# Decoder trunk on eight cores: squares of 36 of 48 norms added on VectorE ahead of the ones matmul

### Which function is being tuned?

```python
def rms_norm(x, g):
    xf = x.astype(jnp.float32)
    y = xf * lax.rsqrt(jnp.mean(xf * xf, axis=-1, keepdims=True) + RMS_EPS)
    return (y * g.astype(jnp.float32)).astype(x.dtype)

# trunk_layer, for x (n, L, 1024)
    h = rms_norm(x, g_pre1) * (1 + sc1) + sh1
    proj = jnp.einsum('bld,de->ble', h, w_in)
    ...
    mixed = jnp.einsum('bld,de->ble', g_conv * y_conv + g_attn * y_attn, w_o)
    x = x + ga1 * rms_norm(mixed, g_post1)
    h2 = rms_norm(x, g_pre2) * (1 + sc2) + sh2
    ff = jnp.einsum('blf,fd->bld', jnp.square(jax.nn.relu(jnp.einsum('bld,df->blf', h2, w_ff1))), w_ff2)
    x = x + ga2 * rms_norm(ff, g_post2)
```

### What was edited?

In 36 norms (all but `pre2` of even tiles and `post1` of odd ones) VectorE adds the squares of chunks 0 to 3 and of 4 to 7, each by three additions in a chain (the last writes bf16 over its own square), and only the two sums go through the matmul with ones. A new step `sum` stands in the list where `ssq` stood. For the very first norm the eight squares get places of their own. The normalised temporaries lose their offset of 128 columns. The product of the bias table with the mask of the sample block (`Esn`, made once at the start) is gone; instead the probabilities of that block are multiplied by the table and then by the mask.

```diff
     return [first + i * (n_units - first) // n_fills for i in range(n_fills)]
 
 
+def added(which, t):
+
+    return (which, t % 2) not in (("pre2", 0), ("post1", 1))
+
+
+def statistic(which, t, l, c):
+    if not added(which, t):
+        return [("ssq", which, t, l, c)]
+    out = [("sum", which, t, l, c)] if c % 4 else []
+    return out + ([("ssq", which, t, l, c)] if c % 4 == 3 else [])
+
+
 def pre_fills(t, l, pre):
     f = [[] for _ in range(13)]
     for i in range(4):
         a, b = 2 * i, 2 * i + 1
         f[i] += [("sq", pre, t, l, a), ("sq", pre, t, l, b)]
-        f[i + 1] += [("ssq", pre, t, l, a), ("ssq", pre, t, l, b)]
+        f[i + 1] += statistic(pre, t, l, a) + statistic(pre, t, l, b)
         f[6 + i] += [("xr", pre, t, l, a), ("xr", pre, t, l, b)]
         f[7 + i] += [("hh", pre, t, l, a), ("hh", pre, t, l, b)]
     f[5] += [("rstd", pre, t, l)]
...
 def post_fills(t, l, post, lag, nxt):
     n = 8 if nxt is None else 12 + lag
     f = [[] for _ in range(n)]
-    f[0] += [("ssq", post, t, l, 7), ("rstd", post, t, l)]
+    f[0] += statistic(post, t, l, 7) + [("rstd", post, t, l)]
     for i in range(4):
         f[1 + i] += [("res", post, t, l, 2 * i)]
     if nxt is not None:
...
         due = []
         if u[0] == "wo" or (u[0] == "ff2" and u[4] == 3):
             if u[3] < 7:
-                due = [("ssq", which, u[1], u[2], u[3])]
+                due = statistic(which, u[1], u[2], u[3])
     return out + due
 
 
...
     for c in range(NCH):
         S += [("sq", "pre1", 0, 0, c)]
         if c:
-            S += [("ssq", "pre1", 0, 0, c - 1)]
-    S += [("ssq", "pre1", 0, 0, 7), ("rstd", "pre1", 0, 0)]
+            S += statistic("pre1", 0, 0, c - 1)
+    S += statistic("pre1", 0, 0, 7) + [("rstd", "pre1", 0, 0)]
     S += [("ada", 0, s) for s in (4, 5, 6, 7, 0, 1, 2, 3)]
     for i in range(5):
         if i < 4:
...
     xh = PT[:].rearrange("p a b c d -> p (a b c d)")[:, 0:2048].bitcast(F32).rearrange("p (c t) -> p c t", c=NCH)
     expS = sb("expS", [128, 2, 1024], F32)
     rD = sb("rD", [128, 1024], F32)
-    tmp = sb("tmp", [128, 3, 512], F32)
-    sqA = sb("sqA", [128, NSQ, 512], BF16)
-    sqB = sb("sqB", [128, NSQ, 384], BF16)
-    sqb = [sqA, sqB]
+    tmp = sb("tmp", [128, 3, 2 + TW], F32)
+    sqb = [sb("sqA", [128, NSQ, TW], BF16), sb("sqB", [128, NSQ, TW], BF16)]
+    acc = sb("acc", [128, 2, TW], F32)
     rstd = [sb("rstdA", [128, 512], F32), sb("rstdB", [128, 384], F32)]
     kT = sb("kT", [128, 896], BF16)
     vt = sb("vt", [128, 7, 128], BF16)
...
     def row(gofs, l):
         return l * 104 + gofs
 
-    def sq_use(key):
+    def sq_free(act, key):
 
         n = plan.sq[key]
-        return plan.sq_at[key[1] % 2, n - NSQ] if n >= NSQ else None
+        if n < NSQ:
+            return
+        which, t, l, c = plan.sq_at[key[1] % 2, n - NSQ]
+        if (which, t, l) == FIRST:
+            return
+        if not added(which, t) or c % 4 == 3:
+            act.wait_ge(ps_full, "ssq", which, t, l, c)
+        else:
+            act.wait_ge(v_sum, which, t, l, max(c, c // 4 * 4 + 1))
 
     def sq_view(key, lo):
         g = Geo(key[1], key[2])
-        return sqb[g.S][:, plan.sq[key] % NSQ, g.off + lo:g.W]
+        if key[:3] == FIRST:
+            return sq0[:, key[3], 128 + lo:512]
+        return sqb[g.S][:, plan.sq[key] % NSQ, lo:TW]
+
+    def acc_view(key, lo):
+        if key[:3] == FIRST:
+            return acc0[:, 128 + lo:512]
+        return acc[:, key[1] % 2, lo:TW]
+
+    def tmp_view(key, lo, hi):
+
+        if key[:3] == FIRST:
+            return (expS[:, 1, 0:512], expS[:, 1, 512:1024], rD[:, 0:512])[tmp_of[key]][:, 128 + lo:128 + hi]
+        return tmp[:, tmp_of[key], 2 + lo:2 + hi]
 
     def lo_of(which, t, l):
         g = Geo(t, l)
...
             _, which, t, l, c = s
             g = Geo(t, l)
             lo = lo_of(which, t, l)
-            if c == 0:
+            if c == (3 if added(which, t) else 0):
                 claim(6 + g.S)
-            pe.wait_ge(a_sq, which, t, l, c)
-            ps_full.done(mm(bank(6 + g.S)[:, g.off + lo:g.W], ones_m[:], sq_view(s[1:], lo), c == 0, c == NCH - 1), s)
+            if added(which, t):
+                pe.wait_ge(v_sum, which, t, l, c)
+            else:
+                pe.wait_ge(a_sq, which, t, l, c)
+            ps_full.done(mm(bank(6 + g.S)[:, g.off + lo:g.W], ones_m[:], sq_view(s[1:], lo), c == (3 if added(which, t) else 0), c == NCH - 1), s)
             if c == NCH - 1:
                 emptied[6 + g.S] = (a_rstd, (which, t, l))
 
...
             b = plan.bank[s]
             act.wait_ge(ps_full, s[:4])
             key = (which, t, l, m)
-            prior = sq_use(key)
-            if prior:
-                act.wait_ge(ps_full, ("ssq",) + prior)
+            sq_free(act, key)
             a_sq.done(e.activation(out=sq_view(key, g.lo), in_=bank(b)[:, g.off + g.lo:g.W], func=AF.Square), key)
             if kind == "ff2" and l == 0 and t >= 2:
                 act.wait_ge(y_out[g.S], t - 2)
...
                     ins = tt(o, x[:, gq * 512:gq * 512 + 512].rearrange("p (s c i) -> p s c i", c=8, i=8), i1, ALU.mult)
                     v_prob.done(ins, *([s[1:]] if gq else []))
                 return
-            ev = Esn[:] if (t, b) == SBLK else E[:, 1 if part == 1 else 0]
+            ev = E[:, 1 if part == 1 else 0]
+            masked = t == 0 and b == 1 and part != 1
             if (t, b) == SBLK:
-                dve.wait_ge(v_set, "Esn")
-            masked = t == 0 and b == 1 and part != 1
+                dve.wait_ge(c_here, "all")
+                v_prob.done(tt(x, x, ev.rearrange("p h i -> p (h i)"), ALU.mult), ("raw",) + s[1:])
+                dve.wait_ge(v_prob, "raw", *s[1:])
+                xv = x.rearrange("p (h i) -> p h i", i=64)
+                v_prob.done(tt(P[:, part].rearrange("p a (c i) -> p (a c) i", i=64), xv, bdm[:].unsqueeze(1).to_broadcast([128, 16, 64]), ALU.mult), s[1:])
+                return
             pv = P[:, part].rearrange("p a n -> p (a n)")
             v_prob.done(tt(pv, x, ev.rearrange("p h i -> p (h i)"), ALU.mult), *([("raw",) + s[1:]] if masked else [s[1:]]))
             if masked:
...
             elif l == 0:
                 dve.wait_ge(y_out[1], t - 2)
             v_hb.done(tt(wide(hb[1][:, c, g.P:TW]), sv, per_seq(l, kb, c), ALU.add), s[1:])
+
+        def sums(s):
+            _, which, t, l, c = s
+            lo = lo_of(which, t, l)
+            key = s[1:4]
+            av = acc_view(s[1:], lo)
+            dve.wait_ge(a_sq, which, t, l, c)
+            if c % 4 == 1:
+                n = last_sums[key[1] % 2].index(s[1:])
+                if n:
+                    dve.wait_ge(v_sum, *last_sums[key[1] % 2][n - 1][:3], last_sums[key[1] % 2][n - 1][3] + 2)
+                v_sum.done(tt(av, sq_view(key + (c - 1,), lo), sq_view(s[1:], lo), ALU.add), s[1:])
+            else:
+                dve.wait_ge(v_sum, which, t, l, c - 1)
+                out = sq_view(s[1:], lo) if c % 4 == 3 else av
+                v_sum.done(tt(out, av, sq_view(s[1:], lo), ALU.add), s[1:])
 
         def mlp(s):
             _, t, l, i = s
...
                 v_set.done(e.memset(epsc[:], EPS), ("eps",))
             elif kind == "ada":
                 ada(s)
-                if s == ("ada", 0, 3):
-                    dve.wait_ge(a_set, "E")
-                    v_set.done(tt(Esn[:], E[:, 1], bdm.unsqueeze(1).to_broadcast([128, 16, 64]), ALU.mult), ("Esn",))
             elif kind == "xc":
                 cx(s)
             elif kind == "uhead":
```

More of the change, by code:

```diff
@@ L27 @@
 SBLK = (5, 2)
+FIRST = ("pre1", 0, 0)
 def _rel_bucket_np(dist):
@@ L463, in emit @@
     E = sb("E", [128, 2, 16, 64], BF16)
-    Esn = sb("Esn", [128, 16, 64], BF16)
-    bdm = expS[:, 1, 0:64]
+    bdm = sb("bdmt", [128, 64], F32)
     diag = sb("diag", [128, 24, 128], BF16)
@@ L475, in emit @@
     us_f = tmp[:, 2, 0:128]
+    sq0 = big[0][:].rearrange("p c t -> p (c t)")[:, 0:4096].rearrange("p (c t) -> p c t", t=512)
+    acc0 = big[0][:].rearrange("p c t -> p (c t)")[:, 4096:5120].bitcast(F32)
     utail = sb("utail", [128, NCH, 2], F32)
@@ L490, in emit @@
     a_evac, a_sq, a_rstd, a_hb, a_exp, a_rd, a_set = (signal(n) for n in ("a_evac", "a_sq", "a_rstd", "a_hb", "a_exp", "a_rd", "a_set"))
-    v_evac, v_u, v_norm, v_hb, v_prob, v_rd, v_mlp, v_set, v_kv = (signal(n) for n in ("v_evac", "v_u", "v_norm", "v_hb", "v_prob", "v_rd", "v_mlp", "v_set", "v_kv"))
+    v_evac, v_u, v_norm, v_hb, v_prob, v_rd, v_mlp, v_set, v_kv, v_sum = (signal(n) for n in ("v_evac", "v_u", "v_norm", "v_hb", "v_prob", "v_rd", "v_mlp", "v_set", "v_kv", "v_sum"))
     w_here = [signal("w_here%d" % i, 16) for i in range(NW)]
@@ L836, in evac @@
                         act.wait_ge(v_hb, "pre1", t + 1, l, 7)
-                a_evac.done(copy(tmp[:, n % 2, g.off + g.lo_u:g.W], pv[:, g.off + g.lo_u:g.W]), (s,))
+                a_evac.done(copy(tmp[:, n % 2, 2 + g.lo_u:2 + TW], pv[:, g.off + g.lo_u:g.W]), (s,))
```

(19 more changed lines are left out.)

### Where does the old version spend its time?

One profiled execution on the slowest core, in us unless ns is written; L12 is line 12 of the kernel. 1 busy time (PEld: TensorE's weight loads), 2 busy tenths in 40 slices (PEclk: granted clock), 3 DMA queues, 4 the chain that ended last, 5 costly groups with the idle time before them and its releaser, 6 DMA issues.

```text
span 2589.6 us, 43270 instructions; the slowest of 8 cores (2580.4 to 2589.6 us)
## 1 busy us (share of the span) xinstructions
PE 2390.7 (92%) x15888; PEld 1408.0 (54%) x15888; DVE 903.7 (35%) x1729; ACT 1049.1 (41%) x1984; POOL 246.8 (10%) x471
## 2 busy tenths in 40 slices
PE   1999899899999799989999989988998999999997
PEld 0655455565667454546555545645454565555564
DVE  1155431225531216551033543022554305254412
ACT  2543442354252355263264344235425416442521
POOL 1111010111111010001010000000000100100000
PEclk9999999999999899999999999989999999999999
DMA  8888565879767794337465355566443645744542
GB/s 173 128 135 133 88 98 89 140 117 155 128 101 117 166 160 72 66 66 131 73 101 96 66 95 94 88 143 130 80 92 66 115 82 86 123 76 82 96 80 77
DMA packets 77451, 272.30 MB, mean 105 GB/s; under 512 B 9344, under 2 KB 11648, under 8 KB 77056
## 3 DMA queue, kind: packets, MB, share of 16 engines
q0 software_dynamic: 67248, 244.38, 56.9%
q1 hardware_dynamic: 10000, 25.14, 3.3%
HBM read 504.12 MB, written 13.65 MB: 200 GB/s over the span
## 4 chain that ended last, share of the span: by engine, by line
PE 80%; DVE 6%; issue 5%; DMA 5%; ACT 4%; SPq 0%; DVEq 0%; POOL 0%; ACTq 0%; POOLq 0%
PE pall L533 80%; DMA bigB<-bias 1%; DVE bigB L972 1%; DMA xA<-xin 1%; ACT sqB L854 1%; DVE bigA L972 1%; DVE regB L972 1%; DMA wslot<-w_ff 1%; DVE rD L972 1%; ACT regB L917 1%; DVE tmp L972 1%; DMA xB<-xin 1%; DMA wslot<-w_ada 1%; DVE regA L972 0%; ACT pall L889 0%
## 5 line engine op out<-in xcount | busy, mean ns | idle before, releaser
L533 PE MATMUL pall<-regB,wslot 128*128 128x384 bf16 x3888 | 670.0, 326 | 20.6 <-DVE rD L972 11.7
L533 PE MATMUL pall<-regA,wslot 128*128 128x384 bf16 (+4 forms) x3888 | 643.2, 319 | 14.7 <-DVE rD L972 6.6
L533 PEld LDWEIGHTS pall<-regB,wslot 128*128 128x128 bf16 x3888 | 375.6, 98 | 278.4 <-issue 39.9
L533 PEld LDWEIGHTS pall<-regA,wslot 128*128 128x128 bf16 x3888 | 372.9, 98 | 245.7 <-issue 37.8
L533 PE MATMUL pall<-bigB,wslot 128*128 128x384 bf16 (+1 forms) x2752 | 469.3, 325 | 2.5 <-DVE bigB L972 2.5
L533 PE MATMUL pall<-bigA,wslot 128*128 128x384 bf16 (+1 forms) x2688 | 438.9, 318 | 8.6 <-DMA wslot<-w_ff 5.5
L533 PEld LDWEIGHTS pall<-bigB,wslot 128*128 128x128 bf16 (+1 forms) x2752 | 262.9, 98 | 175.5 <-issue 11.8
L533 PEld LDWEIGHTS pall<-bigA,wslot 128*128 128x128 bf16 x2688 | 262.0, 98 | 162.0 <-issue 14.4
L854 ACT ACTIVATE sqA<-pall 128x384 bf16<-128x384 f32 (+1 forms) x96 | 45.5, 474 | 424.7 <-PE pall L533 424.6
L1273 POOL DMA_DIRECT2D wslot<-w_ff x192 | 101.3, 529 | 942.2 <-PE pall L533 942.2
L841 ACT ACTIVATE bigB<-pall 128x384 bf16<-128x384 f32 x192 | 94.3, 491 | 153.4 <-PE pall L533 153.4
(11 more groups left out here) (117 smaller groups left out, 1709.9 us busy)
## 6 DMA issues: line engine op xcount, KB each, us to landing
wslot<-w_ff POOLq DMA_DIRECT2D x192, 512.0 KB, 6.8
wslot<-w_in POOLq DMA_DIRECT2D x150, 512.0 KB, 8.2
wslot<-w_ada POOLq DMA_DIRECT2D x48, 512.0 KB, 10.3
wslot<-w_brc POOLq DMA_DIRECT2D x24, 512.0 KB, 6.3
wslot<-w_bra POOLq DMA_DIRECT2D x24, 512.0 KB, 6.1
wslot<-w_o POOLq DMA_DIRECT2D x24, 512.0 KB, 7.4
xA<-xin SPq DMA_DIRECT2D x12, 384.0 KB, 15.6
xB<-xin SPq DMA_DIRECT2D x12, 384.0 KB, 7.0
```

The costliest lines, as they stand in the source:

```text
L533: return e.matmul(out, lhsT=lhsT, rhs=rhs, start=start, stop=stop, **kw)
```

### What were the times without the change?

| | |
|---|---|
| time, median of 3 runs | 2627.28 us (2592.95 to 2881.11) |
| the profiled execution | 2591.1 us, span 2589.6 us |
| PE busy | 2390.7 us (92%), 15888 matmuls |
| DVE busy | 903.7 us (35%), 1729 instructions |
| ACT busy | 1049.1 us (41%), 1984 instructions |
| chain that ended last | PE 80%, DVE 6%, issue 5%, DMA 5%, ACT 4% |
| matmuls with ones | 192 from sqA, 192 from sqB |
| granted TensorE clock, cores | 0.990 to 0.993 |

### Did it help?

Slower: a run takes 4.0% more time than it did.

The changed kernel takes 2698.17 us (median of 4 runs, lowest 2695.34) against 2611.05 us (lowest 2592.95) in the same series. The ratio is 1.0399, 95% interval 1.0375 to 1.0423: about 4% slower, where a gain of 1% was forecast. In some executions of any of the kernels the cores of one die run at a lower granted clock; the ratios leave these out, and where a kernel had hardly any others, only the cores of the other die (4 to 7) are compared.

A forecast was written before the change was run, and what follows sets the result against it. TensorE, busy 92% of the 2589.6 us span, was taken as the bound; 35 + 10 + 0.5 - 8 - 8, about 29 us gained, gave near 2563 us, with the likeliest median put at 2570 us, range 2545 to 2610.

The forecast's parts named there:

- The half microsecond that the start was to gain: At the start, the table product of 1.22 us leaves VectorE's way; chained additions take about 0.7 us back: 0.5 us.
- 35 us of TensorE time removed: In 36 norms, 216 ones matmuls fewer at 0.16 us each save 35 us, all of it on the path.
- the wait behind the output projection of even tiles: There the last sum queues behind a 0.56 us eviction on VectorE: some 1.3 us, six times, 8 us lost.
- the price of one addition: Each of a norm's two sums ends in a VectorE addition before the matmul, about 0.55 us by the nearest row.
- elsewhere I allow 8 us more: Changed norms other than those after the even tile's output projection: additions before the matmuls cost 8 us in all.
- The way to the slower side that the forecast named: 216 VectorE additions delay residuals and normalised chunks, over 1.5 us in each of 36 norms; the kernel ends near 2605 us.
- ten us of waits gone because a wait comes at two chunks and not at eight: In the changed norms TensorE waits 10 us less, mostly at the second MLP product of the odd tile.

### Why was the prediction wrong?

**The main cause.** The change took 216 matmuls (35 us) off TensorE and put 216 additions into VectorE's in-order queue, ahead of matmuls that TensorE, also in order, has to reach. In 12 of the 18 norms that read the residual stream the sum of chunks 0 to 3 stands behind the residual updates of all eight chunks. TensorE's waits at these norms (all but the very first of the kernel, which lies in the start) rose from 30.1 to 137.1 us. In the norm before the MLP of tile 1 the two updates that the sum needs ended at 323.96 us, the sum itself at 329.42 us, and TensorE stood 6.34 us, before 0.51 us. Two smaller causes go with it: two matmuls in place of eight make TensorE wait for a later chunk (some 33 of the 107 us), and long waits lowered TensorE's clock (some 25 us more, an estimate from its busy time). The runs show the place:

- With every norm back at eight matmuls and the rest of the change kept, the kernel took 0.9997 times the time before.
- With additions only in the 18 norms behind an output product it took 0.9996 times the time before (0.9985 to 1.0007). The whole 4% comes with the other 18.
- With two residual updates moved behind the first sum, on VectorE alone and in 12 norms, the time fell from 1.0399 to 1.0193 of the time before. That is half of the loss, by order alone.
- With the additions left out (norms from a quarter of the squares) and still two matmuls a norm, core 6 took 2568.0 us, in the kernel before 2588.9 us and with the additions 2685.9 us. So the additions, with all that they wait for and delay, cost 118 us on that core.
- A fourth buffer for the squares of odd tiles changed nothing (2695.13 us, without it 2695.34 us).

**The sum, as measured.** The span grew by 104.2 us. The waits at ones matmuls account for +113 us (193.1 less 79.8), the matmuls that are gone for -35 us, and TensorE's slower pace for +25 us: its busy time fell by 10.3 us where 35 us were due. That makes +103 us. The half microsecond that the start was to gain did not show: the first dense matmul began at 61.45 us, before at 61.32 us.

**Right: 35 us of TensorE time removed.** 216 matmuls at a pace of 0.16 us were on the path. With the additions left out, TensorE's busy time on core 6 is 2348.4 us, 43 us less than its 2391.8 us before (where the 8 us beyond 35 come from was not traced). Its waits at ones matmuls rose from 79 to 100 us there, and the difference of the two is the 21 us by which that core became faster.

**Right: the wait behind the output projection of even tiles.** The forecast was that the last sum stands there behind an eviction of 0.56 us and costs some 1.3 us, six times. One row of the changed kernel's timeline shows 1.27 us, and the twelve waits of these norms come to 9.0 us (forecast 8).

```profile
285.03 0.32 PE L567 MATMUL pall<-sqA,ones_m 128*128 128x384 bf16 x1 [1.27 <-DVE sqA L1006]
```

**Right: the price of one addition.** It was taken as 0.55 us and measures 0.558 us (median). The Trainium skill, "VectorE: DVE Perf Modes", section "The TRN2 errata — SBUF-src ops pay a fixed extra latency per instruction", gives (N+151)/0.96 ns for an fp32 addition of two tensors; an estimate from it for 384 columns is 557 ns, and the trace agrees, though here one or both of the inputs are bf16. VectorE's total rose by 116 us, where 120 us were foreseen. It was never short of time: 38% busy. The place in its queue mattered, not the load.

**Wrong: "elsewhere I allow 8 us more".** This is the step that failed. It priced the other 30 norms as a square, one addition and a matmul. For the norms on the residual stream the order of VectorE's steps was not read: the list puts the residual update of the next pair of chunks ahead of the additions of the pair before. The waits there grew by 107 us, some 6 us a norm; 74 us of it go with the additions and belong to this term, 33 us stay without them and belong to the next. The way to the slower side that the forecast named came near, but mostly the other way round: there the additions delay the residual updates, and the trace shows the updates ahead of the additions. It was priced at 1.5 us a norm and ended at 2605 us, inside the forecast range; slower by over 2% was given a chance of 3%.

**Wrong: ten us of waits gone because a wait comes at two chunks and not at eight.** It holds in part for the norm behind the MLP: in odd tiles its waits went from 12.8 to 7.9 us, with even tiles from 12.8 to 10.1 us. On the residual stream it is reversed. Eight matmuls in pairs let TensorE do a unit of 1.3 us between two pairs while VectorE and ScalarE made the next; two matmuls make it stand for the fourth chunk at once. Left without additions, these norms still wait 62.7 us against 30.1 us. The clearest case is the change to the next pair of tiles, where the squares wait for inputs from DMA. Changed kernel (ScalarE's squares of the first and of the second pair of chunks, then TensorE):

```profile
897.43 0.94 ACT L913 ACTIVATE sqA<-xA 128x384 bf16<-128x384 f32 x2 [10.64 <-DMA xA<-xin]
...
904.86 0.94 ACT L913 ACTIVATE sqA<-xA 128x384 bf16<-128x384 f32 x2 [6.49 <-DMA xA<-xin]
...
907.45 0.48 PE L567 MATMUL pall<-sqA,ones_m 128*128 128x384 bf16 x1 [16.51 <-DVE sqA L1006]
```

The kernel before went on with the first pair after 6.61 us and stood 1.94 us more for the second:

```profile
867.46 0.89 PE L533 MATMUL pall<-sqA,ones_m 128*128 128x384 bf16 x2 [6.61 <-ACT sqA L880]
868.14 2.77 PE L533 MATMUL pall<-bigB,wslot 128*128 128x384 bf16 x8
...
872.85 0.48 PE L533 MATMUL pall<-sqA,ones_m 128*128 128x384 bf16 x1 [1.94 <-ACT sqA L880]
```

With the additions left out the wait at this place is 15.71 us, so it is the batching and not VectorE that makes it long.

```profile
867.21 0.48 PE L567 MATMUL pall<-sqA,ones_m 128*128 128x384 bf16 x1 [15.71 <-ACT sqA L910]
```

**Missed: what a long wait does to the clock.** The forecast had no term for it. After the wait of 6.34 us the granted clock was 0.62 for 6.8 us, and 24 matmuls took 6.45 us in place of 4.06. A ones matmul that takes 0.41 us or more in place of 0.32 right after a wait marks such a place: there are 17 of them in the changed kernel and 5 with the residual updates moved; in the kernel before they stand only at the two changes of the pair of tiles. The mean granted clock of the cores, 0.990 to 0.993 before, is 0.971 to 0.975 in the changed kernel, and TensorE's 25 us of slower pace are put down to it. At the place where the wait was shortened to 2.88 us the clock stayed at 1.00 and the 24 matmuls took 4.06 us. A short wait is not always safe: one of 2.89 us in the changed kernel, 10 us behind one of 5.93 us, was followed by slow matmuls too. The Trainium skill, "TensorE: Matmul & The Clock Gate", section "HAM oscillation — how this bites in real kernels", says that a long idle gap throttles the array again, so that the next work starts cold. The trace agrees: the slow pace comes behind long waits.

**What stays open.** With the updates moved the kernel is still some 50 us slower than before. Its waits on the residual stream are 101.5 us, of which batching explains about 33 over the 30 of before. The other 38 us would be the additions themselves, between the last square and the matmul, the updates and squares that they in turn delay, and the updates still ahead of the second sum; these were not told apart.

### What carries over to other kernels?

Before work is moved from a busy engine to an idle one, look up where it would stand in the idle engine's queue and which instructions stand ahead of it there; a share of 38% says nothing of that. A producer woven in small steps with its consumer hides its latency, and batching the consumer (two matmuls for eight) took that away here, above all where the inputs came late by DMA. Such a move can pay only where the busy engine has other work for the whole of the new chain: here that nearly held for the norms behind an output product, and even there it only broke even.

### What did the runs show of the hardware?

- The clock costs extra on top of a long wait: about 25 us on 113 us of added waits. It is not in proportion. In the norm before the MLP of tile 1, a wait of 6.34 us was followed by 2.4 us of lost pace, one of 2.88 us (with two residual updates moved) by none.
- An addition of two bf16 inputs into an f32 output took as long as one of an f32 and a bf16 input, 0.56 us for 384 columns, and so did the one of these that writes bf16. An operation with all of its data in bf16 took the same 0.556 us for 768 columns (`bigB<-bigB`). So the sums kept in f32 went at half the pace of bf16 here.
